# Reordering the front of a hybrid layer: x loads, weight splits, bias pieces on GpSimd, and up loads before a store

## The chip, the cores and the metric

One core of one Trainium2 chip. The metric is the device time of one execution in microseconds (us), the median of several runs. A trace comes from one profiled execution.

## The reference, cut to what matters

One layer over 512 tokens of width 1024, all in float32: an SSD (state space) mixer and a differential attention side by side, then a mixture of 32 experts with 4 per token, then a gated projection.

```python
h = rms_norm(x, g_mix, NORM_EPS)
proj = h @ w_in                                   # 1024 -> z, xbc, dt, q, k, v
y_ssd = ssd_mixer(z, xbc, dt, ...)                # conv, chunks of 128, gated norm
y_att = diff_attn_mixer(q, k, v, ...)             # 4 heads, two softmaxes each
x = x + concat([y_ssd, y_att]) @ w_out
t = rms_norm(x, g_ffn, NORM_EPS)
logits = t @ w_router + b_router                  # top 4 of 32, softmax gates
for each expert e and its tokens xb:
    hu = xb @ w_up[e] + b_up[e]                   # 1024 -> 2048
    act = (clip(hu[1::2]) + 1) * gate * sigmoid(1.702 * gate)   # gate = min(hu[::2], 7)
    out += gate_weight * (act @ w_down[e] + b_down[e])
x = x + out
x = x + (p @ w_ple_proj) * sigmoid(rms_norm(x, g_ple) @ w_ple_gate)
return rms_norm(x, g_final)
```

## The kernel before

The kernel writes one instruction stream for each engine by hand: `block.sync` (SP, which issues almost all DMAs into one queue), `block.gpsimd`, `block.scalar`, `block.tensor` and `block.vector`. Each stream runs in program order, and semaphores (`wait_ge`, `then_inc`) hold one stream until another has done its part. So the order of the lines within a stream is the schedule.

Tokens lie in `NT` = 4 tiles of 128 rows. The stages in order:

- *Norm and input projection.* Each x tile (512 KB) is squared on ScalarE (`square_of_tile`, L752), its root taken (`root_of_tile`, L757), scaled on VectorE (`norm_rows`) and turned on TensorE (`turn_rows`). The turned h is split into a high and a low part for exact float32 products: `copy_h` on ScalarE (L763) writes the high part, `split_h` on VectorE (L1636) the low one. w_in comes in 12 chunks of 1 MB through a ring of 3 slots, and each chunk is split the same way: `split_in` on ScalarE (L771) and then on VectorE (L1641). `project(g)` (L1152) multiplies three pairs of parts for each of 24 groups. Group `G_V` = 0 needs chunks 0 and 1, the first half of its matmuls chunk 0 and the second half chunk 1.
- *Attention.* 16 units (a head and a block of 128 queries each) pass through `score` (L1199), `max_unit` (L1744, L1747), `exp_unit` (L836), `weigh` (L1758), `turn_w` (L1209), `copy_w` (L844) and `attend` (L1220). Between the units TensorE projects the 8 groups of the convolution's input (`project_half`) and VectorE runs the convolutions (`conv`, L1730 and L1733), one after every second unit. Chunk 8 feeds the fifth and sixth of these groups.
- *SSD and the output projection*: `ssd_turn`, `ssd_sum`, `ssd_rows` (L1834 to L1845), `norm_y`, `turn_y`, `mix` (L1323, L1329), `add_mixed` (L1797).
- *Router.* For each tile: `turn_rows(1, j)`, `copy_mixed` (L939), `route` (L1369), `norm_mixed` (its rows, `hrow`, are stored to `hn_rows` by `store_hn`), `choose` (the top 4), `place_tile` and `place_tokens` (a token's position in its expert).
- *Bias pieces.* The biases of all experts are split into three bfloat16 pieces stacked on 96 partitions (`bias_rows` 96x3072 float32, `bias_tab` 96x3072 bfloat16). ScalarE rounds (L952, L959, L964), VectorE subtracts what has been rounded (L1946, L1954). The semaphores are `bias_piece`, `bias_rest` and `bias_ready`. SP waits for `bias_ready` before it loads two chunks of w_down for expert 0 (their ring slots hold `bias_rows` until then).
- *Experts.* GpSimd gathers the rows of expert 0 from `hn_rows` after all four stores have landed, and then a loop over experts follows, two at a time: `up_chunk`, `turn_a`, `down` (all L1441), with 8 up loads (`load_up`) and 4 down loads (`load_down`) of 1 MB each per expert in a ring of 12 slots. SP issues a load when the slot's last reader has finished (`up_used`, `down_used`).
- *Tail.* The sums over experts and the gated projection.

The order around the edits, in the streams of the kernel before:

```python
# SP
load_x(0); load_x(1)
# chunks 0 and 1 of w_in, then
load_x(2); load_x(3)
...
sp.wait_ge(mixed, 2 * NT)
for k in (0, 1):
    load_up(0, k)
store_hn(NT - 1)
for k in (2, 4, 5, 6):
    load_up(0, k)
```

Of the kernel before, what the change touches and what calls it, by code (L numbers as in the profile page):

```python
# [55 lines left out]
def hybrid_ssd_diffattn_moe_ple_kernel(  # L56
# [71 lines left out]
    with ctx:  # L128
# [347 lines left out]
        def _(sp):  # L476
            def load_x(j):
                sp.dma_start(xres[:, j, :], x_v[:, j, :]).then_inc(x_loaded[j], 16)

            load_x(0)  # L480
            load_x(1)

# [14 lines left out]
            for m in range(IN_CHUNKS):  # L497
                if m == len(V_CHUNKS):
                    load_x(2)
                    load_x(3)  # L500
# [68 lines left out]
            for k in (0, 1):  # L569
                load_up(0, k)  # L570
            store_hn(NT - 1)
            for k in (2, 4, 5, 6):
                load_up(0, k)
# [108 lines left out]


# [53 lines left out]
        def _(act):  # L737
# [55 lines left out]
            for j in range(NT):  # L793
# [3 lines left out]
                if j == 1:  # L797
                    split_in(0)
                    copy_h(0)
                    split_in(1)  # L800
                    copy_h(1)
# [12 lines left out]
            for g in range(G_QK, G_XBC):  # L814
# [9 lines left out]
                if g % 2 and g < G_XBC - 1:  # L824
                    split_in(5 + (g - G_QK) // 2)
# [29 lines left out]
            for u in range(UNITS):  # L855
# [3 lines left out]
                if u == 0:  # L859
                    split_in(8)  # L860
# [85 lines left out]
            copy_mixed(0)  # L946
            norm_y(3)
            norm_mixed(0)
# [3 lines left out]
            nc.scalar.activation(bias_tab, bias_rows[0:PIECES * E, :], ACT.Copy).then_inc(bias_piece, 1)  # L952
            copy_y(3)
# [149 lines left out]
        def _(pe):  # L1103
# [269 lines left out]
            def place_tile(j):  # L1373
# [5 lines left out]
                if j:  # L1379
                    last = mm(ps[:, 3, j * E:(j + 1) * E], ones[:], earlier[:, j, :], start=False, stop=True)  # L1380
                last.then_inc(placed, 1)
                if j == NT - 1:
                    mm(ps[:, 2, NT * E:(NT + 1) * E], ones[:], earlier[:, j, :], start=True, stop=False)
                    mm(ps[:, 2, NT * E:(NT + 1) * E], ones[:], chosen[:, j, :], start=False, stop=True).then_inc(placed, 1)
# [203 lines left out]
        def _(dve):  # L1588
# [57 lines left out]
            split_in(0)  # L1646
            split_h(0)
            split_in(1)
            norm_rows(2)
            split_h(1)  # L1650
            norm_rows(3)
# [73 lines left out]
            v.tensor_tensor(dts[:, 9, :], d[10], d[8], ALU.subtract).then_inc(cum_args, 1)  # L1725

# [39 lines left out]
            for u in range(UNITS):  # L1766
# [5 lines left out]
                if u == 1:  # L1772
                    split_in(8)
# [151 lines left out]
            def place_tokens(j):  # L1925

                link(v.tensor_copy(val_tab[:, j, 0:1, 2], rankv[:, j, 0:1]))
                dve.wait_ge(placed, j + 1)
                link(v.scalar_tensor_tensor(prod, ps[:, 3, j * E:(j + 1) * E], 1.0, chosen[:, j, :], ALU.add, ALU.mult))
# [15 lines left out]
            dve.wait_ge(bias_piece, 1)  # L1945
# [339 lines left out]
```

## Time and profile before

| | |
|---|---|
| median of 3 runs | 1390.94 us (1390.46 to 1392.52) |
| profiled execution | 1390.46 us |
| its span, first to last instruction | 1388.7 us |
| TensorE, VectorE, ScalarE, GpSimd busy | 1306.6, 464.1, 270.5, 103.8 us |
| mean granted TensorE clock | 0.981 |
| DMA, mean over the span | 331 GB/s |

All times in the rows below are microseconds from the start of the span unless marked ns. PE is TensorE, PEld its weight load, DVE VectorE, ACT ScalarE, POOL GpSimd, SP the engine that issues DMAs, and L1441 is line 1441 of the kernel. In a timeline row stand the start, the length, the engine, the line, the operation, what is written <- what is read, and in brackets the idle time before it and what ended it. An engine that is not the bound may idle at no cost, so each idle time is to be read against the chain of waits: the work, followed back from the last instruction, that each step waited for.

### The profile page before, as it was taken

To read this page: it belongs to the slowest core of one execution; us is meant where nothing else is said; L and a number is where in the kernel's file an instruction comes from. 1 tells how busy PE (TensorE), PEld (TensorE's weight loads), DVE (VectorE), ACT (ScalarE), POOL (GpSimd) and SP (SyncE) were. 2 spreads that over 40 slices of the span, in tenths; PEclk is the share of its full clock that TensorE was granted. 3 is DMA by queue.
4 is the path that set the end of the run, shared out by engine and by line. 5 is a ranking of instruction groups with operands and counts; after the bars stand their busy time and mean duration, and the time that the engine had idled before them with its cause. 6 is when DMAs were issued, how large, how long until landed. Compare 5 with 4: busy or idle time off the path is not lost.

```text
span 1388.7 us, 19439 instructions
## 1 busy us (share of the span) xinstructions
PE 1306.6 (94%) x7232; PEld 568.2 (41%) x7232; DVE 464.1 (33%) x1107; ACT 270.5 (19%) x435; POOL 103.8 (7%) x122
## 2 busy tenths in 40 slices
PE   7999999969999989999999999999999999999986
PEld 5776777743333323323223232233232332323365
DVE  4349875748611111202112111112121211112366
ACT  4334662511100100101000000001000100000435
POOL 1000000000110000000001100000000110000000
PEclk9999999959999999999999999999999999999988
DMA  6412024188999999999999999999999999999851
GB/s 196 151 61 91 31 62 144 46 318 333 418 417 418 417 416 415 415 402 417 418 417 418 417 418 417 415 417 416 418 417 418 417 418 417 416 416 399 324 213 61
DMA packets 106108, 460.12 MB, mean 331 GB/s; under 512 B 20193, under 2 KB 28921, under 8 KB 72818
## 3 DMA queue, kind: packets, MB, share of 16 engines
q1 hardware_dynamic: 99344, 442.75, 79.5%
q0 software_dynamic: 6720, 16.80, 3.1%
q8 instruction: 28, 0.46, 0.1%
q14 instruction: 14, 0.11, 0.0%
q10 hardware_dynamic: 2, 0.00, 0.0%
HBM read 449.41 MB, written 14.68 MB: 334 GB/s over the span
## 4 chain that ended last, share of the span: by engine, by line
PE 62%; DMA 26%; DVE 5%; ACT 4%; issue 2%; SPq 1%; DVEq 0%; POOLq 0%; ACTq 0%
PE ps L1441 45%; DMA ring<-in_w_up_dram 21%; PE ps L1152 8%; DMA ring<-in_w_down_dram 3%; PE ps L1419 2%; PE ps L1559 1%; PE ps L1329 1%; PE ps L1323 1%; SPq L525 1%; DMA hn_rows<-work 1%; DVE xres L2184 1%; PE ps L1199 1%; DMA ring<-in_w_in_dram 1%; DMA zs<-hn_rows,gather_idx 1%; PE ps L1534 1%
## 5 line engine op out<-in xcount | busy, mean ns | idle before, releaser
L1441 PE MATMUL ps<-ring,qkT 128*64 128x512 f32 (+1 forms) x2944 | 586.1, 599 | 30.9 <-DMA ring<-in_w_up_dram 30.3
L1441 PEld LDWEIGHTS ps<-ring,qkT 128*64 128x64 f32 (+1 forms) x2944 | 163.9, 129 | 412.7 <-issue 337.5
L1441 PE MATMUL ps<-ring,xbcT 128*64 128x512 f32 (+1 forms) x1856 | 295.9, 510 | 2.8 <-DMA ring<-in_w_down_dram 2.7
L2028 DVE TENSOR_SCALAR qkT<-ps 128x512 f32<-128x512 f32 (+2 forms) x32 | 26.4, 825 | 506.0 <-PE ps L1441 506.0
L1441 PEld LDWEIGHTS ps<-ring,xbcT 128*64 128x64 f32 (+1 forms) x1856 | 91.1, 125 | 185.2 <-issue 166.0
L709 POOL DMA_INDIRECT y_rows<-zs,scatter_idx x46 | 47.3, 1028 | 861.1 <-ACT zs L992 404.9
L978 ACT ACTIVATE qkT<-ps 128x512 f32<-128x512 f32 (+2 forms) x33 | 23.3, 708 | 349.8 <-PE ps L1419 349.8
L1983 DVE TENSOR_REDUCE slot_tok<-ps 128x1 f32<-128x2 f32 (+1 forms) x34 | 5.5, 160 | 232.3 <-PE ps L1413 232.3
L983 ACT ACTIVATE xbcT<-ps 128x512 f32<-128x512 f32 (+2 forms) x32 | 22.5, 704 | 300.7 <-PE ps L1419 300.7
L699 POOL DMA_INDIRECT zs<-hn_rows,gather_idx x48 | 51.1, 1064 | 341.1 <-issue 303.2
L992 ACT ACTIVATE zs<-ps 128x512 f32<-128x512 f32 (+2 forms) x32 | 22.5, 704 | 270.2 <-PE ps L1441 270.2
L1152 PE MATMUL ps<-h_hi,in_hi 128*128 128x512 f32 x128 | 51.7, 404 | 0.0
L1152 PE MATMUL ps<-h_lo,in_hi 128*128 128x512 f32 x128 | 50.0, 391 | 0.0
L1152 PE MATMUL ps<-h_hi,in_lo 128*128 128x512 f32 x128 | 50.0, 390 | 0.0
L1977 DVE TENSOR_SCALAR vt<-slot_of,pos_tab 128x128 bf16<-128x128 bf16 x188 | 33.8, 250 | 0.0
L1419 PE MATMUL ps<-ident,zs 128*128 128x128 f32 x166 | 26.0, 289 | 7.6 <-issue 7.6
L1641 DVE TENSOR_TENSOR in_lo<-ring,in_hi 128x2048 fp32r<-128x2048 f32 x12 | 27.4, 2288 | 15.4 <-ACT in_hi L771 15.3
L1419 PEld LDWEIGHTS ps<-ident,zs 128*128 128x128 f32 x166 | 18.1, 144 | 33.7 <-issue 33.7
L1559 PE MATMUL ps<-gate_hi,gT 128*128 128x512 f32 x96 | 27.8, 414 | 2.4 <-DVE gT L2200 2.4
L1152 PE MATMUL ps<-in_hi,h_hi 128*128 128x512 f32 x64 | 26.4, 413 | 3.2 <-DVE h_lo L1636 3.2
L1329 PE MATMUL ps<-ring,hT 128*128 128x512 f32 x64 | 28.8, 592 | 0.0
L1152 PEld LDWEIGHTS ps<-h_hi,in_hi 128*128 128x128 f32 x128 | 24.0, 188 | 11.4 <-issue 6.5
(362 smaller groups left out, 1221.0 us busy)
## 6 DMA issues: line engine op xcount, KB each, us to landing
ring<-in_w_up_dram SPq DMA_DIRECT2D x256, 1024.0 KB, 20.7
ring<-in_w_down_dram SPq DMA_DIRECT2D x128, 1024.0 KB, 24.6
ring<-in_w_in_dram SPq DMA_DIRECT2D x12, 1024.0 KB, 6.3
ring<-y_rows SPq DMA_DIRECT2D x3, 2048.0 KB, 9.6
ring<-in_w_out_dram SPq DMA_DIRECT2D x4, 1024.0 KB, 5.0
ring<-in_w_ple_gate_dram SPq DMA_DIRECT2D x4, 1024.0 KB, 10.0
xres<-in_x_dram SPq DMA_DIRECT2D x4, 512.0 KB, 7.5
hn_rows<-work SPq DMA_DIRECT2D x4, 512.0 KB, 5.9
```

Source lines behind the costliest of these rows:

```text
L699: nc.gpsimd.indirect_dma_start(xg[:, g.at:g.at + g.width], None, hn_rows.rearrange("t (a n) -> (t a) n", n=g.width), bass.IndirectOffsetOn ...
L709: nc.gpsimd.indirect_dma_start(y_rows.rearrange("t (a n) -> (t a) n", n=g.width), bass.IndirectOffsetOnAxis(ap=scatter_idx[2 if odd else q ...
L978: nc.scalar.activation(xT[:, 0:w], turned[:, 0:w], ACT.Copy).then_inc(xT_ready, 1)
L983: nc.scalar.activation(aT[:, 0:w], turned[:, 0:w], ACT.Copy).then_inc(aT_ready, 1)
L1152: last = mm(bank, stationary, moving, start=(k == 0 and part == 0), stop=(k == KD - 1 and part == 2))
L1329: last = mm(bank, yT[:, 2 * (c - 2) + f, j * P:(j + 1) * P], ring[:, OUT_RAW[c], f * D + h * BANK:f * D + (h + 1) * BANK], start=False, st ...
L1419: last = nc.tensor.transpose(ps[:, 6 + q // 4, (q % 4) * P:(q % 4 + 1) * P], rows[:, q * P:(q + 1) * P], ident[:])
L1441: last = mm(ps[p * g.rows:(p + 1) * g.rows, bank, 0:n], stationary, moving[:, p * n:(p + 1) * n], start=start, stop=stop, skip_group_check ...
L1559: last = mm(ps[:, 2 * (j % 2) + h, :], x_part[:, k, :], w_part[:, f * D + h * BANK:f * D + (h + 1) * BANK], start=(k == 0 and part == 0), ...
L1641: v.tensor_tensor(in_lo[m % IN_PARTS][:], ring[:, m % IN_RING, :], in_hi[m % IN_PARTS][:], ALU.subtract).then_inc(in_lo_ready, 1)
L1977: ins = v.tensor_scalar(slot_hot[:, q, j, :], slots, pos_tab[:, j, bass.ds(i, 1)], None, ALU.is_equal)
L2028: v.tensor_scalar(gate, ps[:, 0:banks, 0:BANK:2], SWIGLU_LIMIT, None, ALU.min).then_inc(gate_clamped, 1)
```

## The change

Seven edits, all of order, engine or place:

1. SP issues all four x tiles ahead of the first chunk of w_in.
2. At the start ScalarE copies h of tile j - 1 and then splits chunk j - 1 after the root of tile j, for j = 1 and 2. VectorE does `split_h(j)`, `split_in(j)`, `norm_rows(j + 2)` for j = 0 and 1.
3. The split of w_in chunk 8 moves from the first attention units to a place ahead of them, on ScalarE and on VectorE.
4. The two bias subtractions move from VectorE's stream to GpSimd's, after its constants.
5. ScalarE's first bias copy moves ahead of `copy_mixed(0)`, `norm_y(3)` and `norm_mixed(0)`.
6. SP issues four up loads of expert 0, not two, ahead of the last `store_hn`.
7. The matmuls of the experts' counts write another bank and signal together with the last placement; VectorE copies the counts inside `place_tokens(3)`.

```diff
@@ -474,11 +474,8 @@
 
         @block.sync
         def _(sp):
-            def load_x(j):
+            for j in range(NT):
                 sp.dma_start(xres[:, j, :], x_v[:, j, :]).then_inc(x_loaded[j], 16)
-
-            load_x(0)
-            load_x(1)
 
             def load_params():
                 with nc.allow_non_contiguous_dma(reason="small parameters by partition"):
@@ -495,9 +492,6 @@
                         sp.dma_start(dst, src.to_broadcast([P, src.shape[1]])).then_inc(late_params_loaded, 16)
 
             for m in range(IN_CHUNKS):
-                if m == len(V_CHUNKS):
-                    load_x(2)
-                    load_x(3)
                 if m == IN_RING:
                     load_params()
                 if m >= IN_RING:
@@ -566,10 +560,10 @@
             store_hn(2)
 
             sp.wait_ge(mixed, 2 * NT)
-            for k in (0, 1):
+            for k in (0, 1, 2, 4):
                 load_up(0, k)
             store_hn(NT - 1)
-            for k in (2, 4, 5, 6):
+            for k in (5, 6):
                 load_up(0, k)
             sp.wait_ge(norm_turned, 2 * NT + 1)
             for j in (2, 3):
@@ -681,6 +675,12 @@
             assert n == N_CONSTS
 
 
+
+            for q in range(1, PIECES):
+                rows = slice(0, PIECES * E) if q == 1 else slice(q * E, PIECES * E)
+                pool.wait_ge(bias_piece, 1 if q == 1 else PIECES)
+                nc.gpsimd.tensor_tensor(bias_rows[rows, :], bias_rows[rows, :], bias_tab[rows, :], ALU.subtract).then_inc(bias_rest, 1)
+
             def limit(name, value):
                 reg = pool.alloc_register(name)
                 pool.reg_mov(reg, value)
@@ -794,11 +794,9 @@
                 act.wait_ge(x_loaded[j], 16)
                 square_of_tile(j, j)
                 root_of_tile(j)
-                if j == 1:
-                    split_in(0)
-                    copy_h(0)
-                    split_in(1)
-                    copy_h(1)
+                if 1 <= j < 3:
+                    copy_h(j - 1)
+                    split_in(j - 1)
             copy_h(2)
             copy_group(G_V)
             copy_h(3)
@@ -821,7 +819,7 @@
                 elif g == G_QK + 6:
                     act.wait_ge(lam_dots, 1)
                     nc.scalar.activation(lam_s[:, 2:4], lam_s[:, 0:2], ACT.Exp).then_inc(lam_exps, 1)
-                if g % 2 and g < G_XBC - 1:
+                if g % 2:
                     split_in(5 + (g - G_QK) // 2)
             act.wait_ge(cum_args, 1)
             nc.scalar.activation(dts[:, 8:11, :], dts[:, 8:11, :], ACT.Exp).then_inc(cum_exp, 1)
@@ -856,8 +854,6 @@
                 if u + 1 < UNITS:
                     exp_unit(u + 1)
                 copy_w(u)
-                if u == 0:
-                    split_in(8)
                 if u % AH == 2 and u > AH:
                     square_o(u // AH - 1)
                 elif u % AH == 3 and u < UNITS - 1:
@@ -943,13 +939,13 @@
                                          ACT.Copy).then_inc(half_copied, 1)
 
             copy_y(2)
+
+            act.wait_ge(bias_rows_loaded, 16 * 2 * PIECES)
+            act.wait_ge(ssd_turned, NT)
+            nc.scalar.activation(bias_tab, bias_rows[0:PIECES * E, :], ACT.Copy).then_inc(bias_piece, 1)
             copy_mixed(0)
             norm_y(3)
             norm_mixed(0)
-
-            act.wait_ge(bias_rows_loaded, 16 * 2 * PIECES)
-            act.wait_ge(ssd_turned, NT)
-            nc.scalar.activation(bias_tab, bias_rows[0:PIECES * E, :], ACT.Copy).then_inc(bias_piece, 1)
             copy_y(3)
             copy_mixed(1)
             norm_mixed(1)
@@ -1378,10 +1374,10 @@
                 last = mm(ps[:, 3, j * E:(j + 1) * E], strict[:], chosen[:, j, :], start=True, stop=(j == 0))
                 if j:
                     last = mm(ps[:, 3, j * E:(j + 1) * E], ones[:], earlier[:, j, :], start=False, stop=True)
+                if j == NT - 1:
+                    mm(ps[:, 3, NT * E:(NT + 1) * E], ones[:], earlier[:, j, :], start=True, stop=False)
+                    last = mm(ps[:, 3, NT * E:(NT + 1) * E], ones[:], chosen[:, j, :], start=False, stop=True)
                 last.then_inc(placed, 1)
-                if j == NT - 1:
-                    mm(ps[:, 2, NT * E:(NT + 1) * E], ones[:], earlier[:, j, :], start=True, stop=False)
-                    mm(ps[:, 2, NT * E:(NT + 1) * E], ones[:], chosen[:, j, :], start=False, stop=True).then_inc(placed, 1)
 
             turn_rows(1, 0)
             mix(2, 0)
@@ -1643,12 +1639,10 @@
             dve.wait_ge(gain_spread, 1)
             norm_rows(0)
             norm_rows(1)
-            split_in(0)
-            split_h(0)
-            split_in(1)
-            norm_rows(2)
-            split_h(1)
-            norm_rows(3)
+            for j in range(2):
+                split_h(j)
+                split_in(j)
+                norm_rows(j + 2)
             split_h(2)
             split_h(3)
             split_in(2)
@@ -1723,6 +1717,7 @@
             link(v.tensor_copy(dts[:, 8, :], ps[:, 7, 0:NHT]))
             link(v.tensor_copy(dts[:, 10, :], ps[:, 7, NHT:2 * NHT]))
             v.tensor_tensor(dts[:, 9, :], d[10], d[8], ALU.subtract).then_inc(cum_args, 1)
+            split_in(8)
 
             def conv(t):
                 dve.wait_ge(projected, G_XBC + t + 1)
@@ -1769,8 +1764,6 @@
                 if u % AH == 1 and u > AH:
                     keep_o(u // AH - 1)
                 weigh(u)
-                if u == 1:
-                    split_in(8)
                 if u % 2:
                     conv(u // 2)
                 if u % AH == 0 and u:
@@ -1926,6 +1919,8 @@
 
                 link(v.tensor_copy(val_tab[:, j, 0:1, 2], rankv[:, j, 0:1]))
                 dve.wait_ge(placed, j + 1)
+                if j == NT - 1:
+                    link(v.tensor_copy(counts, ps[:, 3, NT * E:(NT + 1) * E]))
                 link(v.scalar_tensor_tensor(prod, ps[:, 3, j * E:(j + 1) * E], 1.0, chosen[:, j, :], ALU.add, ALU.mult))
                 v.tensor_scalar(by_expert[:, j, 0:E], prod, -1.0, None, ALU.add).then_inc(pos_ready, 1)
                 dve.wait_ge(pos_ready, j + 1)
@@ -1942,16 +1937,11 @@
             choose(0)
             rms(NT + 1, D, NORM_EPS)
             norm_mixed(1)
-            dve.wait_ge(bias_piece, 1)
-            v.tensor_tensor(bias_rows[0:PIECES * E, :], bias_rows[0:PIECES * E, :], bias_tab, ALU.subtract).then_inc(bias_rest, 1)
             add_mixed(2, 1)
             choose(1)
             place_tokens(0)
             rms(NT + 2, D, NORM_EPS)
             norm_mixed(2)
-            rows = slice((PIECES - 1) * E, PIECES * E)
-            dve.wait_ge(bias_piece, PIECES)
-            v.tensor_tensor(bias_rows[rows, :], bias_rows[rows, :], bias_tab[rows, :], ALU.subtract).then_inc(bias_rest, 1)
             add_mixed(3, 0)
             dve.wait_ge(mix_turned, 2 * NT)
             link(v.memset(xg[:, KD * E:], 0.0))
@@ -2047,8 +2037,6 @@
                 link(v.tensor_tensor(gates[:], gates[:], small[:, 0:NT].unsqueeze(2).to_broadcast([P, NT, TOPK]), ALU.mult))
 
             def rank_experts():
-                dve.wait_ge(placed, NT + 1)
-                link(v.tensor_copy(counts, ps[:, 2, NT * E:(NT + 1) * E]))
 
                 link(v.scalar_tensor_tensor(key, counts, float(E), iota[:, 0:E], ALU.mult, ALU.subtract))
                 link(v.tensor_scalar(key[:, 0:1], key[:, 0:1], 1e6, None, ALU.add))
```

## Rows read from the trace of the kernel before

**Rows 1.** The page's first line: span and instructions.

```profile
span 1388.7 us, 19439 instructions
```

**Rows 2.** Busy time by stretch, the experts' stretch (engines, granted clock, DMA share, GB/s).

```profile
310.00:1300.00 990.00, 953.76 (x5570) 303.00 (x5570) 214.47 (x652) 88.67 (x128) 93.91 (x91) 1.00 1.01 410
```

**Rows 3.** The chain of waits, 0 to 70 us (start, length, what).

```profile
14.99 7.38 PE ps L1152 x24
29.61 21.77 PE ps L1152 x96
```

**Rows 4.** Timeline of TensorE, 93 to 110 us (in brackets: idle before, releaser).

```profile
95.59 0.49 PE L1199 MATMUL ps<-qkT 64*128 64x128 f32 x4 [1.61 <-ACT work L836]
108.22 0.33 PE L1209 MATMUL ps<-ident,work 128*128 128x128 f32 x1 [1.79 <-DVE work L1758]
```

**Rows 5.** The chain of waits, 240 to 312 us.

```profile
286.71 9.34 DMA hn_rows<-work
```

**Rows 6.** Landings: w_in chunks 0, 1 (issued 1.70, 2.2 us); x tiles 2, 3 (2.71, 3.3).

```profile
DMA to landing us min/median/max: 7.8/9.0/10.1
DMA to landing us min/median/max: 10.8/11.2/11.5
```

**Rows 7.** Groups by line, 0 to 35 us (busy us, mean ns, idle before).

```profile
L1641 DVE TENSOR_TENSOR in_lo<-ring,in_hi 128x2048 fp32r<-128x2048 f32 x3 | 6.9, 2290 | 2.8 <-ACT in_hi L771 2.8
L771 ACT ACTIVATE in_hi<-ring 128x2048 fp32r<-128x2048 f32 x3 | 5.7, 1912 | 1.3 <-DMA ring<-in_w_in_dram 1.3
L763 ACT ACTIVATE h_hi<-ps 128x1024 fp32r<-128x1024 f32 x4 | 4.1, 1016 | 7.8 <-PE ps L1119 7.8
```

**Rows 8.** Busy time by stretch, 16 to 20 us (columns as in Rows 2).

```profile
16.00:20.00 4.00, 4.00 (x13) 3.14 (x12) 3.70 (x6) 1.40 (x5) 0.00 (x0) 0.63 0.60 31
```

**Rows 9.** Timeline of ScalarE, rows from 90 to 277 us.

```profile
90.16 0.60 ACT L781 ACTIVATE qkT<-ps 128x512 f32<-128x512 f32 x1 [3.33 <-PE ps L1152]
...
245.41 1.03 ACT L939 ACTIVATE xbcT<-ps 128x1024 f32<-128x1024 f32 x1 [3.79 <-PE ps L1119]
...
252.49 2.75 ACT L952 ACTIVATE vt<-ring 96x3072 bf16<-96x3072 f32 x1
...
262.97 5.55 ACT L959 ACTIVATE vt<-ring 32x3072 bf16<-32x3072 f32 x2 [4.82 <-DVE ring L1946]
...
276.10 2.76 ACT L964 ACTIVATE vt<-ring 32x3072 bf16<-32x3072 f32 x1 [4.93 <-DVE ring L1954]
```

**Rows 10.** Timeline of VectorE, rows from 93 to 368 us.

```profile
93.80 0.43 DVE L1744 TENSOR_TENSOR ps<-ps,attmask 128x256 f32<-128x256 f32 x1 [2.56 <-PE ps L1199]
...
101.29 2.29 DVE L1641 TENSOR_TENSOR in_lo<-ring,in_hi 128x2048 fp32r<-128x2048 f32 x1 [3.41 <-ACT in_hi L771]
...
245.26 0.69 DVE L1835 TENSOR_TENSOR work<-work 128x512 f32<-128x512 f32 x1
...
259.59 3.35 DVE L1946 TENSOR_TENSOR ring<-ring,vt 96x3072 f32<-96x3072 f32 x1
...
338.92 1.22 DVE L2113 TENSOR_TENSOR xbcT<-xbcT,pos_tab 128x1024 f32<-128x1024 f32 x1
...
365.93 1.22 DVE L2113 TENSOR_TENSOR xbcT<-xbcT,pos_tab 128x1024 f32<-128x1024 f32 x1
```

**Rows 11.** Groups by line, GpSimd alone (columns as in Rows 7).

```profile
L665 POOL CAST iota<-work 128x128 f32<-128x128 int32 x1 | 0.3, 289 | 0.1
L675 POOL CAST step_rank<-work 128x64 f32<-128x64 int32 x1 | 0.2, 236 | 0.1
```

**Rows 12.** Timeline of GpSimd, 338 to 369 us.

```profile
338.66 2.35 POOL L699 DMA_INDIRECT zs<-hn_rows,gather_idx  x1 [28.20 <-DVE gather_idx L1992]
364.96 1.02 POOL L709 DMA_INDIRECT y_rows<-zs,scatter_idx  x1 [23.95 <-ACT zs L992]
366.29 1.73 POOL L709 DMA_INDIRECT y_rows<-zs,scatter_idx  x1 [0.31 <-issue]
```

**Rows 13.** Landings of the four up loads issued from 287.08 to 288.5 us.

```profile
DMA to landing us min/median/max: 11.4/14.7/18.1
```

## The prediction, made before the change was run

> **What bounds the kernel now.** I read the page first, then the table by stretch, then the chain of waits, and then the engines' timelines around each edit. The span is 1388.7 us and the profiled execution took 1390.46, 1.8 more, which the change does not touch [rows 1]. From 310 to 1300 us the kernel streams expert weights with the DMA engines fully busy [rows 2]: nothing in the diff touches that stretch, and when it may begin is set by the stage before it. So the question is how much later or earlier the first expert's matmuls start. In the 310 us before that, three places matter. In the first, the chain of waits is TensorE alone from the first projection group on [rows 3]; a late start there is a late everything. In the second, the attention units, TensorE stands still twice, once for ScalarE's exponentials and once for VectorE's weights [rows 4], and then runs without another gap until the units end. In the third, before the experts, the chain ends in one transfer: the store of the last normalised tile, issued at 286.71, takes 9.34 us to land, and the gather for expert 0 waits for it [rows 5].
>
> **The start: all of x ahead of w_in.** The queue is first in, first out: the first two chunks of w_in landed 7.8 and 10.1 us after their issues at 1.70 and 2.2 (at 9.5 and 12.3), and x tiles 2 and 3, issued after them, 10.8 and 11.5 us after 2.71 and 3.3 (at 13.5 and 14.8) [rows 6]. Those two took 2.5 us behind chunk 1, so ahead of chunk 0 they push it from 9.5 to 12.0. The new orders on ScalarE and VectorE make the rest a single file: the split of chunk 0 (1.91 on ScalarE, 2.29 on VectorE), then the short steps of tile 2's root, whose mean now stands behind that split on VectorE, then ScalarE's copy of h 1 (1.02), then the split of chunk 1 (1.91 and 2.29) [rows 7]. That is 9.4 us, and I allow 0.5 for the root's steps and the handovers: chunk 1 is split at 12.0 + 9.9 = 21.9. The second half of the first projection group needs it: 12 matmuls, 2.7 us at the rate of 96 in 21.77, so the group ends at 24.6 instead of 14.99 + 7.38 = 22.4 [rows 3]. TensorE has no gap after that which could give it back: **+2.3**. Bounds: if x cost chunk 0 nothing, the copy of h 0, now in front of the split, would still hold it to about 10.8, which gives +1.1. If the granted clock, 0.63 on average from 16 to 20 us (a mix of the 1.2 and the 2.4 GHz level, after TensorE stood idle from 11.8), also holds down the second half, the first group's loss over the fast rate (7.38 less 5.44, so 1.9) comes once more: +4.2 [rows 3, 8]. The earlier x tiles buy nothing: their norms were done before TensorE wanted them.
>
> **The eighth w_in split, moved ahead of the attention.** ScalarE finishes the last q/k copy at 90.76, so it now splits until 92.6 [rows 9], and VectorE's 2.29 us follow, to 94.9; behind them stands the first mask and maximum, which began at 93.80 [rows 10]. TensorE's wait at 95.59 grows by **+1.1**. In return the 2.29 us at 101.29, and the 3.41 us for which VectorE waited ahead of them, no longer stand before the first convolution, which then begins when its projection is done (near 100) and not at 103.5. VectorE's weights come some 3.4 - 1.1 = 2.3 us earlier, more than the 1.79 us that TensorE waited for them at 108.22, so that wait is gone: **-1.8**. After it TensorE is the bound, so no more of VectorE's time comes through. Sum **-0.7**; bounds -1.8 (if the maximum is hidden) and +1.2 (if the longer wait lowers the clock, a loss of 1.9 as in the first group).
>
> **The bias pieces, moved from VectorE to GpSimd.** The first ScalarE copy (2.75 us) moves into a hole: ScalarE was idle for 3.79 us before 245.41, from 241.62, so it ends at 244.4 and costs nothing [rows 9]; without the hole it would cost its 2.75. VectorE loses two subtractions of 3.35 us (one is shown; its twin is the same length) [rows 10]. GpSimd gains them. No row shows such an instruction on GpSimd. Two casts there, of 128 and 64 columns, take 289 and 236 ns [rows 11]: by their slope, 0.83 ns a column, one operand of 3072 columns takes 2.8 us with the fixed part, and by the whole 289 ns for each 128 columns, 6.9. I take **6.9**, because this instruction reads two tensors and the slope has one; 2.8 stays as the lower bound. The Trainium skill, "GPSIMD Engine Reference", section Performance versus the Vector engine, has 4497 ns for a two-input add over 2048 columns, by which an estimate would be 6.7 us and the sum 0.2 us per piece smaller; its 2293 ns for VectorE agrees with the 2290 ns of this trace [rows 7].
>
> Whether GpSimd's work lies beside VectorE's is the question on which the forecast turns. Two of GpSimd's DMA instructions took 2.35 and 1.73 us where the usual is 1.02 [rows 12]. Both began around a VectorE tensor-tensor instruction of 1.22 us that reads two tensors of SBUF (338.92 to 340.14 and 365.93 to 367.15), and both ended 0.87 us after it did, at 341.01 and 368.02 [rows 10, 12]. So the two engines shut each other out, at least in that direction. I assume it holds the other way too, for the length of an instruction. The Trainium skill, "SBUF — State Buffer", section SBUF: two separate sides, states that rule: a GpSimd instruction that reads SBUF and a VectorE instruction with two SBUF inputs hold the same pair of ports in turn, whole instructions long. The trace agrees in the one direction that it shows.
>
> Then GpSimd's first piece runs from 244.4 to 251.3, and VectorE's sum of two rows at 245.26 waits for it: 6.0 us [rows 10]. Behind it in VectorE's order are the last SSD norm and the scaled router weights, and in TensorE's order route 0, the turn of y 3 and mix 2 wait for those; all move by 6.0. Later, ScalarE's two copies (5.55 us), which sat idle from 258.15 until VectorE's subtraction, start at 258.15 + 6.0, less whatever the 2.75 us copy no longer takes in front of them (0 to 2.75; I take 1.4): 262.8 to 268.3. The second piece runs on GpSimd to 275.2, and the last copy (2.76) ends at 278.0, where before it ended at 276.10 + 2.76 = 278.9 [rows 9]. So the bias is ready 0.9 us sooner than before and releases the two down loads 0.9 sooner: what VectorE gave up, the blocked stretch took back.
>
> **Two more up loads ahead of the last store.** Four 1 MB loads issued together from 287.08 landed 11.4 to 18.1 us after their issues, the last one issued at 288.5: from 298.5 to 306.6, so 2.7 each [rows 13]. Two more of them stand in front of the store: +5.4. With the down loads 0.9 sooner the store lands **+4.5** later, near 300.5. Its own issue moves less than its place in the queue (286.71 + 6.0 at most is 292.7), so it is the queue that decides. The gather and expert 0 follow one for one.
>
> **The rest, at nothing.** The tokens' counts move into the last placement: two more pairs of 32-column matmuls and a copy, together under 1 us, before expert 0's indices. The 9.34 us of the store cover that [rows 5]; uncovered it would cost its 1 us. The eighth split leaves units 0 and 1 as said, and GpSimd's queue holds nothing else until the store has landed.
>
> **Sum.** 2.3 - 0.7 + 4.5 = +6.1 on the profiled 1390.46: 1396.6. The median of the runs, 1390.94, is 0.5 above that execution, so I forecast **1397.1**.
>
> **Rivals.**
> - *GpSimd works beside VectorE, or is short.* For it: nothing shows GpSimd holding VectorE up, only the reverse. Then the first shift of 6.0 is gone. GpSimd's pieces are off every path, the bias is ready 6.9 us sooner (0.9 + 6.0), and the store lands 5.4 - 6.9 = -1.5. Sum +0.1: about 1391, not slower. Between the cases each microsecond of blocking adds one, so it decides at 2.7 us of blocking: under that, the change is within what can be told from none. 25%.
> - *The clock.* The longer wait before the attention, or the later first group, costs 1.9 us each on top: 1399.0 to 1400.9. Against it: the waits of 1.6 and 1.8 us at 95 and 108 were followed by matmuls at the fast rate. 12%.
> - *The queue's order does not bind* (x and the up loads slip past what follows): the start is +1.1 and the store lands with its issue, some 4 us later by the blocking less the 3.35 us pieces, or 3 sooner without blocking: 1395 or 1388. The landings in order speak against it. 8%.
> - The forecast holds the remaining 55%.
>
> **How the numbers follow.** 1397.1 is the likeliest case. Its own range, with the bounds of the start (+1.1 to +4.2) and of the bias (±1.4), is 1394.5 to 1400. The range to be held 8 times in 10 also takes in the first rival and most of the clock's: 1389 to 1401. About 0.2%, 2.8 us, is what a measurement of this kernel tells from no change. Slower by more than that: the forecast, the clock and half of the third, less the forecast's low end, 0.68. Within: most of the first rival, 0.22. Faster: its low end and the rest of the third, 0.10.
>
> **What the changed profile would show.** Chunk 0 of w_in landing near 12 and the first projection group ending near 24.6. TensorE's wait near 95 about 2.7 us long (with the shift), and none near 108. Two GpSimd subtractions of 5 to 7 us; beside the first, a two-input VectorE instruction that starts late or takes about 6 us longer. No VectorE instruction held there would make the prediction wrong by itself. The last store landing 14 us or more after the mixing ends, behind four up loads. If chunk 0 lands at 9.5, the first term falls; if the store lands before 296, the third.

## The result, and the profile after

The changed kernel takes 1401.57 us, the median of 4 runs (1401.27 to 1402.87); the kernel before, on the same chip, 1391.73 (4 runs, 1390.46 to 1394.08). The ratio is 1.0069, 95% interval 1.0054 to 1.0086: **slower by 9.8 us**, where 6.1 was forecast and 1401.0 was the top of the range. The direction was right, the size was not. The profiled execution took 1400.92; its page says:

```profile
span 1399.1 us, 19440 instructions
```

The span is 10.4 us longer than in [rows 1]. The chain of waits of the changed kernel (start us, length, what) shows where they come in:

```profile
16.35 8.53 PE ps L1148 x24
...
32.12 21.77 PE ps L1148 x96
...
99.58 4.43 PE ps L1148 x12
...
248.33 5.76 DVE work L1828
259.35 3.62 PE ps L1365 x16
265.59 3.94 PE ps L1319 x12
...
295.64 12.24 DMA hn_rows<-work
308.96 6.54 DMA zs<-hn_rows,gather_idx
318.82 24.62 PE ps L1437 x136
```

The first group ends at 24.88 (before 22.37) and the 96 matmuls that follow start at 32.12 for 29.61 [rows 3]: 2.5 us. The store lands at 307.88 for 296.05 [rows 5], 11.8 us later. Expert 0 starts at 318.8 where it started at 308.2, 10.6 later, and from there to the end it is 1080.3 us for 1080.5. So the whole difference is made in front of the experts, as the prediction had it.

TensorE's timeline has the wait near 95, now longer, none near 108 [rows 4], and a wait that was not there before:

```profile
99.09 0.49 PE L1195 MATMUL ps<-qkT 64*128 64x128 f32 x4 [2.60 <-ACT work L834]
...
259.35 0.85 PE L1365 MATMUL ps<-zs,xbcT 128*128 128x32 f32 x3 [4.73 <-DVE zs L1896]
```

What follows both waits is slow. In the table by stretch (start:end, length, TensorE's busy time and instructions, granted clock, DMA share, GB/s) the clock is at its lower level, 1.2 GHz (0.50), right behind each:

```profile
98.00:100.00 2.00, 0.91 (x6) 1.00 0.64 156
100.00:102.00 2.00, 2.00 (x8) 0.68 0.95 368
102.00:104.00 2.00, 2.00 (x6) 0.50 0.00 1
...
255.00:260.00 5.00, 0.65 (x3) 0.77 0.05 7
260.00:265.00 5.00, 5.00 (x25) 0.50 0.54 203
265.00:270.00 5.00, 5.00 (x17) 0.70 0.01 3
```

The 12 matmuls at 99.58 take 4.43 us and not the 2.95 of the kernel before. From 259.35 to 269.52 TensorE does what it did in 6.1 us before (route 0, the turn of y 3, a turn of rows, 12 matmuls of mix 2): 4.1 us are lost after the wait, beside the wait itself.

The 4.73 us come from VectorE. First GpSimd's timeline, then VectorE's:

```profile
247.48 6.05 POOL L682 TENSOR_TENSOR ring<-ring,vt 96x3072 f32<-96x3072 f32 x1 [239.77 <-ACT vt L945]
273.83 6.03 POOL L682 TENSOR_TENSOR ring<-ring,vt 32x3072 f32<-32x3072 f32 x1 [20.30 <-ACT vt L955]
```

```profile
248.33 5.75 DVE L1828 TENSOR_TENSOR work<-work 128x512 f32<-128x512 f32 x1
...
275.29 0.19 DVE L1905 FIND_INDEX8 work<-work 128x8 uint32<-128x32 f32 x1
275.51 4.38 DVE L1906 CAST work<-work 128x4 f32<-128x4 uint32 x1
```

The sum of two rows that took 0.69 us [rows 10] takes 5.75, and ends 0.55 us after GpSimd's first piece. The second piece does the same to a cast of four columns (0.17 us in the kernel before). Behind that cast in VectorE's order is tile 2's mean square, for which ScalarE waits, with the last bias copy behind it (ScalarE's timeline, from the two copies that the second piece waits for):

```profile
268.21 5.55 ACT L955 ACTIVATE vt<-ring 32x3072 bf16<-32x3072 f32 x2
...
282.78 0.20 ACT L757 ACTIVATE rstd<-ssq 128x1 f32<-128x1 f32 x1 [4.75 <-DVE ssq L1603]
283.01 2.76 ACT L960 ACTIVATE vt<-ring 32x3072 bf16<-32x3072 f32 x1
```

That copy releases the down loads, and they stand first in SP's queue:

```profile
285.79 0.90 SPq L519 DMA_DIRECT2D ring<-in_w_down_dram  x2
286.74 0.47 SPq L553 DMA_DIRECT2D hn_rows<-work  x1
290.46 2.21 SPq L511 DMA_DIRECT2D ring<-in_w_up_dram  x4
295.64 0.33 SPq L553 DMA_DIRECT2D hn_rows<-work  x1
```

In the kernel before, the down loads went out at 278.88:

```profile
278.88 0.90 SPq L525 DMA_DIRECT2D ring<-in_w_down_dram  x2
```

Of the 6.9 us between, 3.07 were there when VectorE began the sum of two rows (248.33 for 245.26 us), so 3.8 are the bias's own.

### The profile page after: what moved, and what is told of

It is laid out like the page before. It is cut to its first block, busy times and chain, and to the rows that moved or that the text cites. A ratio compares the mean times of both kernels' runs of the same rounds, so it can differ in the third digit from the quotient of the medians.

```text
span 1399.1 us, 19440 instructions
## 1 busy us (share of the span) xinstructions
PE 1310.4 (94%) x7232; PEld 571.5 (41%) x7232; DVE 467.6 (33%) x1105; ACT 270.4 (19%) x435; POOL 115.9 (8%) x124
## 4 chain that ended last, share of the span: by engine, by line
PE 64%; DMA 26%; DVE 5%; ACT 3%; issue 1%; SPq 1%; DVEq 0%; POOLq 0%; ACTq 0%
PE ps L1437 44%; DMA ring<-in_w_up_dram 21%; PE ps L1148 8%; DMA ring<-in_w_down_dram 3%; PE ps L1415 2%; PE ps L1325 2%; PE ps L1319 1%; PE ps L1555 1%; DMA hn_rows<-work 1%; SPq L519 1%; DMA ring<-in_w_in_dram 1%; DVE xres L2172 1%; PE ps L1195 1%; PE ps L1115 1%; PE ps L1530 1%
## 5 line engine op out<-in xcount | busy, mean ns | idle before, releaser
L682 POOL TENSOR_TENSOR ring<-ring,vt 96x3072 f32<-96x3072 f32 (+1 forms) x2 | 12.1, 6039 | 260.1 <-ACT vt L945 239.8
L1637 DVE TENSOR_TENSOR in_lo<-ring,in_hi 128x2048 fp32r<-128x2048 f32 x12 | 27.4, 2289 | 14.2 <-ACT in_hi L771 14.1
## 6 DMA issues: line engine op xcount, KB each, us to landing
ring<-in_w_down_dram SPq DMA_DIRECT2D x128, 1024.0 KB, 24.6
```

Source lines behind the costliest of these rows:

```text
L1637: v.tensor_tensor(in_lo[m % IN_PARTS][:], ring[:, m % IN_RING, :], in_hi[m % IN_PARTS][:], ALU.subtract).then_inc(in_lo_ready, 1)
```

## The experiments

Each was timed against the kernel before on the same chip. "Us" is the ratio less 1 times that median (1391.5 to 1392.8).

| run | what | ratio (95%) | us |
|---|---|---|---|
| 1 | start alone | 1.0007 (0.9997 to 1.0018) | +1.0 |
| 2 | eighth split alone | 0.9988 (0.9978 to 0.9998) | -1.7 |
| 3 | bias alone | 1.0026 (1.0014 to 1.0039) | +3.6 |
| 4 | two up loads alone | 1.0024 (1.0013 to 1.0036) | +3.3 |
| 5 | start and split | 1.0022 (1.0013 to 1.0031) | +3.1 |
| 6 | bias early, no GpSimd | 0.9959 (0.9945 to 0.9972) | -5.7 |
| 7 | changed kernel, waits filled | 1.0047 (1.0033 to 1.0060) | +6.5 |
| 8 | bias, pieces cut in 8 | 1.0005 (0.9996 to 1.0015) | +0.7 |
| 9 | before, waits filled | 0.9996 (0.9987 to 1.0005) | -0.6 |
| 10 | split, wait filled | 0.9994 (0.9986 to 1.0003) | -0.8 |
| 11 | start and split, wait filled | 1.0008 (0.9999 to 1.0017) | +1.1 |
| 12 | bias early, all waits filled | 0.9933 (0.9921 to 0.9945) | -9.3 |
| 13 | bias, wait filled | 1.0020 (1.0011 to 1.0029) | +2.8 |
| 14 | bias, second piece cut | 1.0020 (1.0009 to 1.0032) | +2.8 |
| 15 | bias, both | 1.0004 (0.9995 to 1.0013) | +0.6 |

### One part at a time (runs 1 to 5)

Their edits are the hunks of the diff above: the two `load_x` hunks and the new orders of `split_in`, `copy_h` and `split_h` (1), the three about `split_in(8)` and `split_in(5 + ...)` (2), those that name `bias_piece` (3), and the one with `store_hn(NT - 1)` (4). The fifth is 1 and 2 together.

> The kernel before with the start alone changed (all four x tiles ahead of w_in on the queue, and the new orders of the first splits on ScalarE and VectorE). If what the changed kernel shows at its start is carried through the attention, because TensorE has no gap in which to give it back: the first projection group ends near 24.9 us instead of 22.4, and the whole is 2.3 to 2.5 us longer (ratio about 1.0017). If the attention's two waits (1.61 and 1.79 us) absorb a part, under 1 us (1.0005).

> The kernel before with the eighth split of w_in alone moved ahead of the attention. By the prediction: TensorE's wait near 95 us grows by 1.1, the one near 108 is gone, and the whole is 0.7 us shorter (0.9995). If the longer wait near 95 costs the clock afterwards, as the changed kernel looks (12 to 14 matmuls in 4.5 us, before 3.0): 0.3 to 0.8 us longer (1.0004).

> The kernel before with the bias alone changed (subtractions on GpSimd, ScalarE's first copy earlier), the queue as before. By the prediction the bias is ready 0.9 us sooner and the store lands 0.9 sooner: 0.9 us shorter (0.9994). If the stretch blocked on VectorE, and what TensorE and ScalarE lose behind it, decide: the down loads go out some 4 us later, the last store lands about 3.4 us later, the whole is 3 to 4 us longer (1.0025). If GpSimd did not hold VectorE up: 3 us shorter or more (0.998).

> The kernel before with the two more up loads alone put ahead of the last store. If the queue is first in, first out, each is 2.7 us: the store lands 5.4 us later, near 301.4, and the whole is 4 to 5.4 us longer (1.0035). If the store slips past the loads on the 16 engines, no change.

> The kernel before with the start and the eighth split changed together, the bias, the queue and the counts as before. If the two add as they did alone (ratios 1.0007 and 0.9988): 0.9995, 0.7 us shorter. By the prediction's two terms (2.3 less 0.7): 1.6 us longer, 1.0011. If the one profile of the changed kernel is typical, with 1.5 us lost to the clock after the longer wait near 99 us: 3 us longer, 1.0022.

Measured: +1.0, -1.7, +3.6, +3.3 and, the first two together, +3.1 us. Start with split, bias and up loads add to 10.0, which is the whole (9.8) within the some 3 us by which these two figures are uncertain: the counts' edit, which was not run by itself, is worth nothing that shows. The bias and the loads are settled by this. The bias costs what the second theory of its expectation said, against a forecast of 0.9 the other way. With the loads alone, the store (chain of waits) lands at 304.3, behind four loads:

```profile
96.22 4.54 PE ps L1152 x12
111.48 4.17 PE ps L1152 x12
...
289.71 14.61 DMA hn_rows<-work
305.40 6.25 DMA zs<-hn_rows,gather_idx
315.28 24.53 PE ps L1441 x135
```

The two rows at 96 and 111 carry a warning. This kernel is the same as before up to there, waits 1.61 us as before, and yet its 24 projection matmuls start at 169.90 and not at 166.69: in this execution the clock fell behind both waits, and 3.2 us were gone by then. Without those 3.2 us the store lands 5.1 us later than before, 5.4 by forecast, and expert 0 starts 3.9 later. Of nine profiles with the 1.61 us wait (kernel before, runs 1, 3, 4, 6, 8 and 13 to 15) this is the only one with a slow block behind it. With the 2.60 us wait that the moved split leaves, all three have one (chains of waits of runs 2 and 5, and 4.43 above):

```profile
97.16 4.34 PE ps L1150 x12
```

```profile
99.89 4.53 PE ps L1142 x12
```

So a profile says what an execution did with the clock, and only the median says what a kernel does. The runs leave a point open: alone, start and split add to -0.7, and together they cost 3.1; each figure is uncertain by 1.3 to 1.5. In the single profiles they nearly add: the 24 projection matmuls near 167 us start 3.2 us later than before in run 1, 0.5 in run 2 and 3.3 in run 5.

### The waits filled (runs 7, 9, 10, 11)

```diff
+                if u == 0:
+                    for _ in range(10):
+                        mm(ps[:, 6, :], h_hi[:, 0, 0:P], h_hi[:, 0, :], start=True, stop=True)
                 if u + 2 < UNITS:
                     score(u + 2)
...
             mix(2, 0)
+            pe.wait_ge(ssd_read, NT)
+            pe.wait_ge(seg_exp, 2 * NT)
+            for _ in range(18):
+                mm(ps[:, 3, :], oT[0][:, 0, 0:P], out_hi[0][:, 0:BANK], start=True, stop=True)
             route(0)
```

Run 7 is the changed kernel with both, matmuls whose result nothing reads. Runs 10 and 11 are runs 2 and 5 with the first block; run 9 is the kernel before with 6 there and 6 more ahead of `turn_w(2)`.

> The changed kernel with idle TensorE time filled: 10 matmuls of 512 columns whose result nothing reads in the wait of 2.6 us near 96 us (2.3 us at the fast rate), 18 in the wait of 4.7 us ahead of the first router matmuls (4.1 us). If TensorE's slow matmuls behind these two waits (1.5 and 4.1 us lost) come from its standing still: the matmuls behind them run at the fast rate, and the whole is 4 to 5.6 us under the changed kernel, ratio to the kernel before near 1.003. If the slow rate has another cause, or what follows waits for VectorE, ScalarE or the queue anyway: unchanged, 1.007.

> The kernel before with TensorE's two attention waits filled: 6 matmuls of 512 columns that nothing reads ahead of the scores near 95 us (1.4 of the 1.61 us), 6 more ahead of the turned weights near 108 (1.4 of 1.79). If the matmuls behind these waits run at the slow rate in some executions (one profile of five shows 4.5 and 4.2 us for 12 of them, the others 2.95): no slow block, less scatter, median 0.5 to 2 us under the kernel before. If the slow blocks are rare or are not from standing still: the same median.

> The eighth split alone moved, with 10 unread matmuls in the 2.6 us wait that it leaves near 96. If the prediction's account of the move is right but for the clock (1.0 longer wait, 1.8 us of wait gone): 0.7 to 0.8 us under the kernel with both waits filled. If the wait near 108 costs nothing once it is filled, as it lies beside other late work: no difference between the two.

> The start and the eighth split moved together, with the 10 unread matmuls. If what made the two together cost 3.1 us where they cost 1.0 and -1.7 alone is the slow block behind the 2.6 us wait: the start's full 2.5 us and no more stands between this and the eighth split alone with its wait filled. If the two hinder each other in another way: over 3.5 us.

In run 7 the 12 matmuls behind the first wait take 2.96 us (chain of waits), and the router's first matmuls start after a wait of 0.64 (timeline of TensorE):

```profile
99.80 2.96 PE ps L1148 x12
...
168.31 5.50 PE ps L1148 x24
```

```profile
257.90 0.85 PE L1368 MATMUL ps<-zs,xbcT 128*128 128x32 f32 x6 [0.64 <-DVE zs L1903]
```

From there to the end of the same 12 matmuls of mix 2 it takes 6.1 us, the value of the kernel before. So the slow blocks come from TensorE's own standing still. Mixing ends 5.5 us earlier than in the changed kernel, the store lands 4.1 earlier, and 3.1 of it reach the median (9.6 to 6.5, both by the ratio): somewhat less than forecast, because the queue in front of the store takes a part (it goes out 5.2 earlier).

Run 9 is inconclusive (-1.8 to +0.7 us). Runs 10 and 11 say two things. With its wait filled, the start and the split together cost 1.1 and not 3.1. And the start's share, run 11 less run 10, is 1.9, near its forecast of 2.3 (both ratios are uncertain by 1.2 us). Runs 9 and 10 do not differ in the median; in their profiles the stretch from the first group's end to the 24 projection matmuls is 144.3 us in run 9 and 143.3 in run 10, so the split itself is worth about 1.0 when the clock holds, 0.7 by forecast.

### GpSimd's pieces cut (runs 8, 13, 14, 15)

```diff
-                nc.gpsimd.tensor_tensor(bias_rows[rows, :], bias_rows[rows, :], bias_tab[rows, :], ALU.subtract).then_inc(bias_rest, 1)
+                for a in range(8):
+                    cols = slice(a * 3 * D // 8, (a + 1) * 3 * D // 8)
+                    nc.gpsimd.tensor_tensor(bias_rows[rows, cols], bias_rows[rows, cols], bias_tab[rows, cols], ALU.subtract).then_inc(bias_rest, 1)
```

ScalarE's waits on `bias_rest` count the eight. Run 8 cuts both pieces of run 3, run 14 the second alone; run 13 is run 3 with the 18 matmuls ahead of `route(0)`, run 15 both.

> The kernel with the bias alone changed, each GpSimd subtraction of 3072 columns cut into 8 of 384 (0.76 us each by the slope of the whole). If GpSimd shuts VectorE out for one instruction at a time: no VectorE instruction is held for more than about 0.8 us at once, several are held a little, and the whole comes between the kernel before and the uncut one (1.000 to 1.0026). If VectorE is starved for as long as GpSimd has work: one instruction of 5 to 6 us again, 1.0026.

> The kernel with the bias alone changed, plus 18 unread matmuls in the 4.7 us wait ahead of the first router matmuls. If the clock after that wait is what the prediction lacked, by itself: some 4 us of the 4.5 that the bias cost more than forecast come back, ratio near 0.9995. If the last bias copy behind the second held VectorE instruction decides when the down loads go out: 1.5 to 3 us come back (the second piece itself starts earlier), 1.001.

> The kernel with the bias alone changed, the first GpSimd subtraction whole, the second cut into 8. If the second hold (4.3 us on a cast of 4 columns, with ScalarE's last copy behind it) delays the down loads: they go out 2 to 3 us earlier, ratio near 1.001. If the slow matmuls and the mixing's end decide: unchanged, 1.0026.

> Both at once: the wait filled and the second subtraction cut. If clock and second hold together make up what the prediction lacked: 4 to 5 us come back and the whole is where the prediction's bias term had it, 0.9 us under the kernel before, ratio 0.9994. If something else is in it: 1.001 or more.

GpSimd's and VectorE's timelines in run 8:

```profile
243.81 8.64 POOL L688 TENSOR_TENSOR ring<-ring,vt 96x384 f32<-96x384 f32 x8 [236.06 <-ACT vt L956]
```

```profile
246.11 1.45 DVE L1846 TENSOR_TENSOR work<-work,zs 128x512 f32<-128x512 f32 x1
247.49 1.40 DVE L1851 TENSOR_TENSOR work<-work,dts 128x512 f32<-128x512 f32 x1
248.92 0.69 DVE L1852 TENSOR_TENSOR work<-ps,work 128x512 f32<-128x512 f32 x1
249.64 0.91 DVE L1857 TENSOR_SCALAR ssq<-ssq 128x2 f32<-128x2 f32 x1
```

No instruction is held for more than 0.76 us, about one cut piece. The eight take 8.64 us, where a whole one takes 6.05. The second eight, beside the routing's short instructions, take less:

```profile
267.71 7.13 POOL L688 TENSOR_TENSOR ring<-ring,vt 32x384 f32<-32x384 f32 x8 [15.26 <-ACT vt L966]
```

So a part of the excess, up to 1.1 us, may be the price of cutting, and at least 1.5 are GpSimd's being held as well. The engines take turns, an instruction at a time. Summed, VectorE loses 2.9 us up to the router weights instead of 5.1, TensorE's wait is 2.60 instead of 4.73, and the bias costs 0.7 us and not 3.6. The second theory, that VectorE starves while GpSimd has work, falls. The clock is not spared: the work from route 0 to the 12 matmuls of mix 2 takes 9.4 us, 6.1 in the kernel before. But the down loads go out at 278.00, ahead of the up loads by 5.8 us, and the store (chain of waits) lands 5.1 us after its issue and not 9.3:

```profile
289.01 5.13 DMA hn_rows<-work
```

So with the queue clear, late mixing costs nothing in this profile: counted from VectorE's sum of two rows, the store goes out 2.9 us later than before and lands 1.3 earlier.

Runs 13 to 15 divide the bias's miss. In run 3 it costs 3.6; with the wait filled 2.8, with the second piece cut 2.8, with both 0.6. The down loads (SP's timeline) went out at 283.65 in run 3, and in runs 13 and 15:

```profile
280.25 0.90 SPq L525 DMA_DIRECT2D ring<-in_w_down_dram  x2
```

```profile
279.32 0.90 SPq L525 DMA_DIRECT2D ring<-in_w_down_dram  x2
```

Each takes away a part: counted from VectorE's sum of two rows, expert 0's gather starts 3.9 us later than before in the profile of run 3, 2.1 in run 13, 1.4 in run 14 and 0.4 in run 15. In the medians the two together give back 3.0 of the 4.5 us by which the term was off. The 0.9 us below the kernel before that the prediction had stays outside the interval (-0.7 to +1.8). Here the filled wait did not hold the clock as in run 7. The work from route 0 to the 12 matmuls of mix 2, 10.3 us in run 3, takes 7.7 in runs 13 and 15, not 6.1, and the table by stretch (columns as above) has for run 13:

```profile
255.00:260.00 5.00, 4.36 (x30) 0.77 0.54 196
```

The 1.6 us that are still lost there are about the remaining 1.5; that they are the same is not shown. The new order of ScalarE's first copy was not run by itself.

### The bias without GpSimd, early (runs 6 and 12)

```diff
+            act.wait_ge(bias_rows_loaded, 16 * 2 * PIECES)
+            act.wait_ge(ssd_turned, NT)
+            nc.scalar.activation(bias_tab, bias_rows[0:PIECES * E, :], ACT.Copy).then_inc(bias_piece, 1)
             copy_y(2)
+            act.wait_ge(bias_rest, 1)
+            rows = slice((PIECES - 1) * E, PIECES * E)
+            nc.scalar.activation(bias_tab[rows, :], bias_rows[rows, :], ACT.Copy).then_inc(bias_piece, 1)
...
             ssd_decay(3)
+            dve.wait_ge(bias_piece, 1)
+            v.tensor_tensor(bias_rows[0:PIECES * E, :], bias_rows[0:PIECES * E, :], bias_tab, ALU.subtract).then_inc(bias_rest, 1)
             add_mixed(1, 1)
```

The second subtraction stands where the first did, the other two copies after `norm_mixed(1)` on ScalarE. Run 12 adds run 9's matmuls, and 10 of `ones` by `ones` ahead of `project(G_V)`.

> The kernel before with the bias alone moved, all of it on ScalarE and VectorE: the 96-row copy after the last segment exponential (ScalarE idle from 235.7 to 241.0), the first subtraction ahead of the sum of tile 1's second half (VectorE idle from 239.0 to 241.0 and 241.7 to 244.5), the next copy after that (ScalarE idle to 245.4), the second subtraction where the first was, the last copy right behind it. If what sets the end is the queue ahead of the last store (down loads released by the bias at 278.9, then the up loads) and VectorE's 3.35 us ahead of the last sums: the bias is ready near 266, the down loads are out of the way, the store lands 4 to 7 us earlier, ratio 0.995 to 0.997. If only the store's own latency counts, or what follows waits for the expert's loads anyway: within 2 us of the kernel before.

> The bias moved early on ScalarE and VectorE, both attention waits filled (6 and 6 unread matmuls), and 10 of 128 columns put in the first wait of TensorE, 11.8 to 15.0 us. If the three add: 5.7 us from the bias, 0.5 to 2 from the attention, up to 1.9 from the first projection group (7.38 us where 24 matmuls at the fast rate take 5.44): 7 to 9 us under the kernel before, ratio 0.994. If the first group's slow half is not from standing still: 6 to 7 us.

SP's timeline of run 6:

```profile
264.64 0.90 SPq L525 DMA_DIRECT2D ring<-in_w_down_dram  x2
...
278.35 0.82 SPq L517 DMA_DIRECT2D ring<-in_w_up_dram  x2
...
283.76 2.34 SPq L517 DMA_DIRECT2D ring<-in_w_up_dram  x4
287.55 0.38 SPq L577 DMA_DIRECT2D work<-in_w_ple_proj_dram  x1
```

The down loads leave 14.2 us sooner and have landed when the up loads go. The last load shown is issued once the last store has landed: 287.55, before at 296.14. Now the gather waits for its indices at 289.18, not for the store. This is 5.7 us faster than the kernel before, by moving two copies and one subtraction into idle stretches and the rest up behind them. Run 12 is the fastest, 9.3 us (7.7 to 11.0). Its first group (chain of waits), without a wait in front of it, beside that of run 10, whose start is the kernel before's:

```profile
14.26 5.64 PE ps L1152 x24
```

```profile
15.13 5.76 PE ps L1150 x24
```

Run 10 reached 5.76 without filled matmuls there; in ten other profiles with the old start the group took 7.07 to 8.40. In the table by stretch the clock is at 0.50 from 16 to 18 us in the kernel before, and at 1.00 throughout in run 10. In runs 3, 9, 14 and 15 the table has 1.00 there too, yet the first matmuls start 0.43 us apart, as they do at 0.50 in the kernel before, and the later ones 0.23. So the slow half of that group is the clock's, and it differs between executions of the same code; that filled matmuls keep it away is shown by one profile only.

## Why the prediction missed, step by step

**The start: right.** Forecast +2.3, the group's end at 24.6. In the profile +2.5 and 24.88. That the end fits so well is in part luck: chunk 1 was split at 21.53 (21.9 by forecast), and the clock, at 1.2 GHz (0.50) from 16 to 22 us, held the group's end 0.65 us beyond that and the 2.7 of the second half. In the runs 1.0 alone (-0.4 to 2.5) and 1.9 between runs 10 and 11.

**The eighth split: the moves were right, the cost of the longer wait was not.** The wait grew by 1.0 (1.1 by forecast) and the one near 108 is gone. But the prediction kept the loss of the clock for a bound (+1.2), since the waits of 1.6 and 1.8 us were followed by fast matmuls. At 2.60 us they were slow in all three profiles, about 1.5 us each time. Start and split together: forecast +1.6, measured +3.1, with the wait filled +1.1.

**The bias: the step that failed.** "So the bias is ready 0.9 us sooner than before and releases the two down loads 0.9 sooner: what VectorE gave up, the blocked stretch took back." They went out 3.8 us later, and the part alone costs +3.6. The first half of the step held: GpSimd's piece took 6.05 us (6.9 by forecast) and VectorE lost 5.1 (6.0). Two things behind it were left out. The wait of 4.73 us that this gives TensorE is followed by 4.1 us lost at the low clock; the prediction moved TensorE's later work by the length of the block alone, and looked for the clock only near 95 and at the start. And the second piece was given a length and no victim, though VectorE's routing of tile 2 runs beside it, with ScalarE's last bias copy behind. Less the 3.07 us from earlier stages, the down loads went out at 282.7, 4.7 later than the 278.0 of the forecast. Of these 2.3 lie ahead of ScalarE's two copies (268.21, so 265.1 for 262.8), and 3.1 between the second piece's end (279.86) and the last copy (283.01); the shorter piece gave 0.9 back. Run 15, with the wait filled and the second piece cut, costs 0.6.

The rule that the prediction drew on held, and reached further than it was used. The Trainium skill, "SBUF — State Buffer", section Who interferes with whom, counts copies, casts and tensor-scalar instructions among those that can contend with GpSimd, where their operands let them run in a mode that uses both port pairs, and says of tensor reductions on this chip that they never do. The trace agrees: the cast of 4 columns was held for 4.2 us, a tensor-scalar of 2 columns took 0.91 for 0.17, and a reduction beside the cut pieces of run 8 took 0.40 (0.39 in the kernel before).

**The up loads: the mechanism right, the size a little high.** The queue decided: with them alone the store landed 5.1 us later in the profile, after its execution's own clock losses are taken off (5.4 by forecast). Expert 0 then started 3.9 later, mostly because the gather took 6.25 us for 7.20, and the runs have +3.3 (1.8 to 5.0). "One for one" was not exact.

**The rest** was worth nothing, as said. The rival that GpSimd works beside VectorE fell at once. The clock rival named the right cause and one place where it cost, the wait before the attention (1.5 us of its 1.9). At the first group, its other place, the end came only 0.3 us after the forecast's 24.6; the dear place, ahead of the router, it did not name. In sum: +1.6, -0.9 and +5.4 became +3.1, +3.6 and +3.3.

## What to carry to other kernels

Before work is moved to GpSimd, list every VectorE instruction that will run beside it, in each place where it runs, casts and tensor-scalars too, and who waits behind each. Cutting the GpSimd instruction holds VectorE for one short piece at a time (run 8). A wait put on TensorE costs its length and can cost slow matmuls behind it as well (here behind all four unfilled waits of 2.60 us, three ahead of the attention and run 8's ahead of the router, and behind one of nine of 1.61), so every new or longer one has to be priced at both. Here the same work on the same engines, put into stretches where both were idle, gained 5.7 us, and unread matmuls in the three waits brought the gain to 9.3.

## What the runs showed of the hardware

- The clock in identical code differs from execution to execution: 12 matmuls behind the same 1.61 us wait took 2.95 to 2.99 us, and 4.54 in one profile; the first group of 24 took 5.76 to 8.40 us.
- GpSimd and VectorE hold each other up by turns: eight pieces that fill 6.05 us as one instruction took 8.64 us beside VectorE's long sums and 7.13 beside its short instructions, and VectorE's instructions that read one tensor from PSUM (0.69 us) were not held.
- A wait filled with unread matmuls does not always keep the clock up: with 0.64 us of the router's wait left, the same work behind it took 6.1 us in run 7 and 7.7 in runs 13 and 15.
